# Second product of the MLP: eight load buffers, token groups of 3, 2 and 3 tiles, residual tiles reloaded in the wide groups

## The edit

The load buffers for `w2` and for the hidden values go from 4 to 8 each (`AHEAD`). The order of tiles is cut into groups of 3, 2 and 3 instead of 3, 3 and 2, so the sample matmuls now lie in a group of three tiles; after the last step four tails follow instead of three. The residual tiles are reloaded at steps 8, 10, 12, 20, 22, 72, 74 and 76 instead of at every second step from 4 to 18. The buffers move within the memory that the first product's operands leave free, so the first loads and roundings wait for other counts of `product`. The loads of the first four steps are spread over two places among the last stores, and the row of gains is loaded at step 8.

```diff
--- before.py
+++ after.py
@@ -396,10 +396,12 @@
     low_at = {B11: 0, B21: 1, B22: 2, T1: 3, T3: 4, T2: 5, T4: 6}
     quarter_of = {B11: 0, T1: 0, T3: 1, B21: 2, T4: 2, B22: 3, T2: 3}
     order_x = (B11, B21, B22, T1, T3, T2, T4)
-    groups = [(0, 3), (3, 3), (6, 2)]
+    groups = [(0, 3), (3, 2), (5, 3)]
+    AHEAD = 8
     steps = [(g, f) for g in range(3) for f in range(NF)]
     S_ALL = len(steps)
-    tail_at = {NF * (g + 1) - 1 + i: 3 * g + i for g in range(2) for i in range(3)}
+    tail_at = {NF * (g + 1) - 1 + i: groups[g][0] + i for g in range(2) for i in range(groups[g][1])}
+    reload_at = {8: 0, 10: 1, 12: 2, 20: 3, 22: 4, 72: 5, 74: 6, 76: 7}
     with Stage(nc, name) as S:
         W = S.sb("W", [P, SLOTS, 2, 512], F32R)
         raw = S.sb("raw", [P, 2, KD, 2 * P])
@@ -409,9 +411,9 @@
         first = ExitStack()
         XB = first.enter_context(nc.sbuf_tensor(f"s_{name}_XB", [P, 7, 2, 4, 512], F32R))
         first.close()
-        w2b = S.sb("w2b", [P, 4, D])
-        hraw = S.sb("hraw", [P, 4, 3 * P])
+        hraw = S.sb("hraw", [P, AHEAD, 3 * P])
         hh, hl = (S.sb(n, [P, 2, 3 * P], F32R) for n in ("hh", "hl"))
+        w2b = S.sb("w2b", [P, AHEAD, D])
         w2h, w2l = (S.sb(n, [P, 3, D], F32R) for n in ("w2h", "w2l"))
         y = S.sb("y", [P, 2, D])
         junk = S.sb("junk", [P, D])
@@ -437,8 +439,8 @@
         gain_row_in, gain_col_in, stack_in = S.sem("gain_row_in"), S.sem("gain_col_in"), S.sem("stack_in")
         w1_in = [S.sem(f"w1_in{i}") for i in range(2)]
         stored = [S.sem(f"stored{i}") for i in range(CR)]
-        w2_in = [S.sem(f"w2_in{i}") for i in range(4)]
-        h_in = [S.sem(f"h_in{i}") for i in range(4)]
+        w2_in = [S.sem(f"w2_in{i}") for i in range(AHEAD)]
+        h_in = [S.sem(f"h_in{i}") for i in range(AHEAD)]
         x_in = [S.sem(f"x_in{i}") for i in range(NT)]
         meaned, rooted_in, inverted, scaled_act, scaled_dve, s_turned, turned, gained, x_high, x_summed, x_low, xs_made = (
             S.sem(s) for s in ("meaned", "rooted_in", "inverted", "scaled_act", "scaled_dve", "s_turned", "turned", "gained",
@@ -483,22 +485,22 @@
 
             def load_w2(s):
                 f = s % NF
-                if s < 4:
+                if s < AHEAD:
+                    sp.wait_ge(product, N - (5 if s < 3 else 4 if s < 7 else 3))
+                else:
+                    sp.wait_ge(low2, s - AHEAD + 1)
+                if s - AHEAD >= 2 * NF:
+                    sp.wait_ge(sample_used, (s - AHEAD - 2 * NF) // 2 + 1)
+                sp.dma_start(w2b[:, s % AHEAD], w2v[:, f, :]).then_inc(w2_in[s % AHEAD], 16)
+
+            def load_h(s):
+                g, f = steps[s]
+                if s < AHEAD:
                     sp.wait_ge(product, N - 6)
                 else:
-                    sp.wait_ge(low2, s - 3)
-                if s - 4 >= 2 * NF:
-                    sp.wait_ge(sample_used, (s - 4 - 2 * NF) // 2 + 1)
-                sp.dma_start(w2b[:, s % 4], w2v[:, f, :]).then_inc(w2_in[s % 4], 16)
-
-            def load_h(s):
-                g, f = steps[s]
-                if s < 4:
-                    sp.wait_ge(product, N - 5)
-                else:
-                    sp.wait_ge(low_h, s - 3)
+                    sp.wait_ge(low_h, s - AHEAD + 1)
                 t0, n = groups[g]
-                sp.dma_start(hraw[:, s % 4, 0:n * P], G.hd[f, :, t0 * P:(t0 + n) * P]).then_inc(h_in[s % 4], 16)
+                sp.dma_start(hraw[:, s % AHEAD, 0:n * P], G.hd[f, :, t0 * P:(t0 + n) * P]).then_inc(h_in[s % AHEAD], 16)
 
             for p in range(PAIRS):
                 if p + 2 < PAIRS:
@@ -513,18 +515,24 @@
                     sp.wait_ge(activated, q + 1)
                     sp.dma_start(G.hd[2 * p + f, :, half * 512:(half + 1) * 512], cr[:, q % CR]).then_inc(stored[q % CR], 16)
                     if p == PAIRS - 1 and j == 0:
-                        for s in range(4):
+                        for s in range(2):
+                            load_h(s)
                             load_w2(s)
+                    if p == PAIRS - 1 and j == 1:
+                        for s in range(2, 4):
                             load_h(s)
+                            load_w2(s)
             for j in range(CR):
                 sp.wait_ge(stored[j], 16 * len(range(j, 4 * PAIRS, CR)))
             sp.wait_ge(s_squared, PAIRS)
-            sp.dma_start(gB[:], bc(gain.rearrange("(o n) -> o n", o=1), [P, D])).then_inc(gain_row_in, 16)
             for s in range(4, S_ALL):
                 load_w2(s)
                 load_h(s)
-                if s % 2 == 0 and s < 20:
-                    t = s // 2 - 2
+                if s == AHEAD:
+                    sp.wait_ge(product, N)
+                    sp.dma_start(gB[:], bc(gain.rearrange("(o n) -> o n", o=1), [P, D])).then_inc(gain_row_in, 16)
+                if s in reload_at:
+                    t = reload_at[s]
                     sp.dma_start(G.x[:, t, :], G.xd[:, t, :]).then_inc(x_in[t], 16)
             sp.wait_ge(gain_row_in, 16)
 
@@ -619,7 +627,7 @@
                 for q in range(2):
                     for n in range(2):
                         o = 64 * q + 32 * n
-                        ins = nc.tensor.matmul(G.ps[o:o + NS, 2, :], hs[:, s % NF - 1 + q, :], w2b[:, (s - 1 + q) % 4, n * 512:(n + 1) * 512],
+                        ins = nc.tensor.matmul(G.ps[o:o + NS, 2, :], hs[:, s % NF - 1 + q, :], w2b[:, (s - 1 + q) % AHEAD, n * 512:(n + 1) * 512],
                                                start=(s == 2 * NF + 1), stop=(s == S_ALL - 1), tile_position=(0, o))
                 ins.then_inc(sample_used, 1)
 
@@ -658,7 +666,7 @@
 
             g, f = divmod(s, NF)
             if f == 0:
-                eng.wait_ge(tile_done, 3 * g)
+                eng.wait_ge(tile_done, groups[g][0])
             else:
                 eng.wait_ge(used, (NF - 1) * g + f)
 
@@ -701,15 +709,15 @@
                     act.wait_ge(product, N - 3)
                 else:
                     used_before(act, s - 2)
-                act.wait_ge(w2_in[s % 4], 16 * (s // 4 + 1))
-                nc.scalar.copy(w2h[:, s % 3], w2b[:, s % 4]).then_inc(high2, 1)
+                act.wait_ge(w2_in[s % AHEAD], 16 * (s // AHEAD + 1))
+                nc.scalar.copy(w2h[:, s % 3], w2b[:, s % AHEAD]).then_inc(high2, 1)
 
             def round_h(s):
                 n = groups[steps[s][0]][1] * P
                 if s >= 2:
                     used_before(act, s - 1)
-                act.wait_ge(h_in[s % 4], 16 * (s // 4 + 1))
-                nc.scalar.copy(hh[:, s % 2, 0:n], hraw[:, s % 4, 0:n]).then_inc(high_h, 1)
+                act.wait_ge(h_in[s % AHEAD], 16 * (s // AHEAD + 1))
+                nc.scalar.copy(hh[:, s % 2, 0:n], hraw[:, s % AHEAD, 0:n]).then_inc(high_h, 1)
 
             def tail(t):
                 if t >= 2:
@@ -798,10 +806,9 @@
                     tail(tail_at[s])
                 if s - 1 in tail_at:
                     square_x(tail_at[s - 1])
-            tail(6)
-            tail(7)
-            tail(8)
-            for t in range(6, 9):
+            for t in range(5, 9):
+                tail(t)
+            for t in range(5, 9):
                 square_x(t)
 
         @block.vector
@@ -864,13 +871,15 @@
                 nc.vector.scalar_tensor_tensor(out=c, in0=c, scalar=0.0, in1=c, op0=ALU.max, op1=ALU.mult).then_inc(activated, 1)
 
             def low_w2(s):
+                if s == 0:
+                    dve.wait_ge(product, N - 2)
                 dve.wait_ge(high2, s + 1)
-                nc.vector.tensor_tensor(w2l[:, s % 3], w2b[:, s % 4], w2h.bitcast(F32)[:, s % 3], ALU.subtract).then_inc(low2, 1)
+                nc.vector.tensor_tensor(w2l[:, s % 3], w2b[:, s % AHEAD], w2h.bitcast(F32)[:, s % 3], ALU.subtract).then_inc(low2, 1)
 
             def rest_of_h(s):
                 n = groups[steps[s][0]][1] * P
                 dve.wait_ge(high_h, s + 1)
-                nc.vector.tensor_tensor(hl[:, s % 2, 0:n], hraw[:, s % 4, 0:n], hh.bitcast(F32)[:, s % 2, 0:n],
+                nc.vector.tensor_tensor(hl[:, s % 2, 0:n], hraw[:, s % AHEAD, 0:n], hh.bitcast(F32)[:, s % 2, 0:n],
                                         ALU.subtract).then_inc(low_h, 1)
 
             def tail(t):
```

## What the kernel has to compute

```python
def sq_relu_mlp(xn, w1, w2):                    # w1: 1024 x 4096, w2: 4096 x 1024
    return jnp.square(jax.nn.relu(xn @ w1)) @ w2

for l in range(DEPTH):                          # DEPTH = 2
    ...                                         # mixer and cross attention
    xp = xp + rmsnorm(sq_relu_mlp(rmsnorm(xp, g[4]), w_ff1[l], w_ff2[l]), g[5])
    xs = xs + rmsnorm(sq_relu_mlp(rmsnorm(xs, g[4]), w_ff1[l], w_ff2[l]), g[5])
```

## Baseline

| | |
|---|---|
| time, median of 3 runs | 3717.67 us |
| profiled execution | 3724.84 us, span 3723.0 us |
| TensorE matmul busy | 3300.7 us (89%) |
| VectorE busy | 1864.7 us (50%) |
| ScalarE busy | 1420.7 us (38%) |
| second product, idle of TensorE before matmuls of L179 | 111.5 us in all, 107.3 us of it ended by `s_mlp_hl` of VectorE (L873) |
| ScalarE cast of `w2`, L705 | 192 times, mean 1049 ns |
| VectorE subtraction for `w2`, L868 | 192 times, mean 1225 ns |
| load of 512 KB of `w2`, issue to landing | median 4.0 us, 192 times |

### One profiled run, no edit

How to read it: one execution, slowest core, us unless ns; L and a number is a source line. 1 busy time by engine, 2 the same in 40 slices (tenths; PEclk the granted TensorE clock), 3 DMA queues, 4 the chain that set the end, 5 groups by cost and what they waited for, 6 DMA issues and landing times. The chain is left out here.

```text
span 3723.0 us, 43104 instructions
## 1 busy us (share of the span) xinstructions
PE 3300.7 (89%) x16243; PEld 2429.1 (65%) x16243; DVE 1864.7 (50%) x3389; ACT 1420.7 (38%) x2593; POOL 156.2 (4%) x168
## 2 busy tenths in 40 slices
PE   8879988877988999999967999988888999999975
PEld 6724643455775777788744777676776777788743
DVE  5667996533435755544423341075435655544422
ACT  6454644632435422234422431263436322234422
POOL 0020110041000000000000000011000000000000
PEclk9989998998999999999988999998998999999987
DMA  3122112074122232375432111102122223375433
GB/s 102 25 69 77 40 49 100 13 247 160 35 91 85 79 106 91 115 242 173 138 112 75 60 35 35 35 6 74 35 91 85 94 91 102 128 228 174 141 105 112
DMA packets 212145, 358.66 MB, mean 96 GB/s; under 512 B 40807, under 2 KB 128591, under 8 KB 211940
## 3 DMA queue, kind: packets, MB, share of 16 engines
q1 hardware_dynamic: 200164, 313.96, 26.4%
q0 software_dynamic: 11776, 41.95, 3.4%
HBM read 303.42 MB, written 52.13 MB: 96 GB/s over the span
## 5 line engine op out<-in xcount | busy, mean ns | idle before, releaser
L179 PE MATMUL ps<-s_mlp_w2l,s_mlp_hh 128*128 128x512 f32 x1024 | 425.5, 415 | 111.5 <-DVE s_mlp_hl L873 107.3
L868 DVE TENSOR_TENSOR s_mlp_w2l<-s_mlp_w2b,s_mlp_w2h 128x1024 fp32r<-128x1024 f32 x192 | 235.2, 1225 | 544.1 <-ACT s_mlp_w2h L705 544.1
L705 ACT CAST s_mlp_w2h<-s_mlp_w2b 128x1024 fp32r<-128x1024 f32 x192 | 201.5, 1049 | 605.2 <-PE ps L181 311.2
L181 PE MATMUL ps<-s_mlp_w2h,s_mlp_hh 128*128 128x512 f32 x1024 | 419.1, 409 | 0.0
L180 PE MATMUL ps<-s_mlp_w2h,s_mlp_hl 128*128 128x512 f32 x1024 | 418.0, 408 | 0.0
L179 PE MATMUL ps<-s_mlp_XB,s_mlp_W 128*128 128x512 f32 x896 | 364.9, 407 | 12.1 <-DVE s_mlp_W L840 12.1
L181 PE MATMUL ps<-s_mlp_XB,s_mlp_W 128*128 128x512 f32 x896 | 356.2, 398 | 0.0
L180 PE MATMUL ps<-s_mlp_XB,s_mlp_W 128*128 128x512 f32 x896 | 353.9, 395 | 0.0
L179 PEld LDWEIGHTS ps<-s_mlp_w2l,s_mlp_hh 128*128 128x128 f32 x1024 | 203.2, 198 | 194.9 <-DVE s_mlp_w2l L868 121.9
L181 PEld LDWEIGHTS ps<-s_mlp_w2h,s_mlp_hh 128*128 128x128 f32 x1024 | 203.4, 199 | 45.2
L180 PEld LDWEIGHTS ps<-s_mlp_w2h,s_mlp_hl 128*128 128x128 f32 x1024 | 204.2, 199 | 41.8
(11 more groups left out here) (590 smaller groups left out, 6253.4 us busy)
## 6 DMA issues: line engine op xcount, KB each, us to landing
s_mlp_w2b<-w_ff SPq DMA_DIRECT2D x192, 512.0 KB, 4.0
s_mlp_raw<-w_ff SPq DMA_DIRECT2D x32, 1024.0 KB, 5.9
hidden_scratch<-x SPq DMA_DIRECT2D x128, 256.0 KB, 2.0
s_mlp_hraw<-hidden_scratch SPq DMA_DIRECT2D x128, 192.0 KB, 3.1
x_kb<-cache_mem_k SPq DMA_DIRECT2D x16, 512.0 KB, 7.5
x_vb<-cache_mem_v SPq DMA_DIRECT2D x2, 4096.0 KB, 20.6
x_scratch<-x SPq DMA_DIRECT2D x16, 512.0 KB, 2.6
x<-x_scratch SPq DMA_DIRECT2D x16, 512.0 KB, 4.3
```

The costliest lines, as they stand in the source:

```text
L179: nc.tensor.matmul(out, ah, bl, start=first, stop=False, skip_group_check=True)
L181: return nc.tensor.matmul(out, ah, bh, start=False, stop=last, skip_group_check=True)
L705: nc.scalar.copy(w2h[:, s % 3], w2b[:, s % 4]).then_inc(high2, 1)
L868: nc.vector.tensor_tensor(w2l[:, s % 3], w2b[:, s % 4], w2h.bitcast(F32)[:, s % 3], ALU.subtract).then_inc(low2, 1)
```

## A guess before measuring

TensorE was taken to set the pace in the second product, kept full only by groups of three tiles. 77 us less there, minus about 2 and 1 us, gave 74 us per MLP, 148 in both: 3570 us, range 3553 to 3596.

## On the chip

New time over old: 0.9641, so faster.

The changed kernel took 3585.72 us (median of 4 runs, 3581.34 to 3589.05) against 3719.11 us for the kernel before, run beside it (median of 4, 3717.34 to 3720.66). The ratio is 0.9641, with a 95% interval of 0.9624 to 0.9657: 133 us less. The profiled execution of the changed kernel took 3589.05 us, with a span of 3587.2 us.

What follows compares the result with a forecast made beforehand.

Steps and rivals of the forecast that it cites:

- TensorE idled 3.7 us in every pair of steps of the last group: Last group, second product: w2 buffers free only after the sample matmuls; TensorE idle 3.72 us, 16 times per MLP.
- the load's round trip: Last group: load issued at 3527.60, TensorE resumes at 3534.16; eight buffers let loads run steps ahead, off the path.
- the new order's times: Second product in groups of 3, 2 and 3: 131 + 96 + 149 = 376 us, against 453 us before.
- the low clock: Last group: clock 0.82 to 0.84, about half the matmuls after each gap low; goes when the round trips leave the path.
- the new group of two tiles: Middle group of the second product: 3.0 us per step, limited by roundings for the next step, 96 us in all.
- The prediction's strongest way to a slower kernel: Middle group's 0.3 us stalls hold the clock low through both later groups; about 3930 us; slower given 0.02.
- The first group: First group of three tiles in the second product: 131 us, the same before and after the change.
- the later first subtraction: Second product: the first subtraction comes later and gives back about 1 us per MLP.
- The fourth tail after the last step: End of the second product: four tails instead of three give back about 2 us per MLP.
- 77 us per second product: Each second product goes from 453 us to 376 us, 77 us less, before what is given back.
- 148 us in all: Whole kernel: 74 us saved per MLP, 148 us in both.
- the last: New last group of three tiles: 131 us plus 16 sample blocks of 1.1 us, about 149 us.

## Afterwards

### Why the prediction was right, and which terms were off

**The cause.** The prediction said that before the change TensorE idled 3.7 us in every pair of steps of the last group, since a w2 buffer came free only after the sample matmuls, and that eight buffers would end it. This was right but for the count: the trace shows the gap, 3.7 us on average, in 14 of the 16 pairs and not in all. With four buffers, and the sample matmuls made to read another tile so that nothing held the w2 buffers for them (which leaves out the computing of the sample rows), the kernel took 3562.8 us and not 3717.6. With eight buffers alone it took 3573.4 us. The main cause of the measured 133 us is that the loads of the last group no longer wait for the sample matmuls: the pair of steps there took 12.44 us before, and takes 6.66 us with eight buffers in the same order of groups. In the new order, where the last group has three tiles, the pair takes 13.3 us with four buffers and 9.39 us with eight.

**What the prediction left out.** It took the load's round trip as the limit. The gap needs a second condition beside the late load, the order in which ScalarE and VectorE work: the hidden values of the next step lay in their buffer, but their rounding stood behind a w2 rounding that waited for its load. With that order turned and nothing else, four buffers and the old groups gave 3563.1 us, 154 us less than before. The load still went out only after the sample matmuls, but no longer stopped the next step. Taking away either condition, the late load or the order, ends nearly the whole loss: the last group, 186.8 us before, took 107.2 us without the hold and 106.8 us with the order turned. By the Trainium skill's page "PSUM — Partial Sum Buffer", section "Engine vs sequencer instructions", the queues of ScalarE and VectorE are strictly first in, first out. The trace agrees: with the new order of groups and four buffers a cast of loaded hidden values started at 3550.28 us, right behind a w2 cast that had waited until 3549.33 us for its load.

**The groups of 3, 2 and 3.** The prediction added up the new order's times without saying what the order brings. Alone, with four buffers, it brought 17 us (3700.8 us), as a step of three tiles (a wide step, 4.1 us) doesn't cover the 6.6 us until the next step's hidden values are ready either. On top of the eight buffers it cost about 12 us: with these the old order took 3573.4 us (3569.9 to 3574.1) and the new one 3585.7 us (3581.3 to 3589.1), and the same 3585.7 us (3582.6 to 3588.1) with the reloads of the residual tiles put back. The 95% intervals of the ratios to the kernel before, 0.9596 to 0.9628 and 0.9624 to 0.9657, just meet. The second products of the first and second MLP took 377.2 and 375.5 us in the old order against 381.4 and 381.0, and the fourth tail adds 1.8 us per MLP. In the old order the narrow steps (two tiles) share a group with the blocks of sample matmuls, which give the roundings time; in the new order they stand alone and wait for them. Two of them then take 5.83 us, and 5.44 us when the hidden values are rounded first.

**The low clock.** The prediction said that the low clock would go with the gaps. This was right: the granted clock of the last group rose from 0.84 to 1.00, while TensorE's busy share rose from 73% to nearly 100%. (With eight buffers and the old order, where the group is the same as before, it is 1.00 too.) Its price can be read from the pairs: 12.44 - 6.66 = 5.78 us, of which about 3.8 us are the gap (3.7 us of idle time after a matmul that is shown 0.16 us longer than the distance to the next), so an estimate of 2 us per pair, 28 us per MLP over 14 pairs, is what the matmuls at the lower of the two levels cost. At full clock the main matmuls start every 0.23 us. In the kernel before they were at the lower level at once when TensorE resumed at 3521.95 us, and 1.5 us after it resumed at 3534.16 us:

```profile
3536.10 0.63 PE L180 MATMUL ps<-s_mlp_w2h,s_mlp_hl 128*128 128x512 f32 x1
...
3536.53 0.63 PE L181 MATMUL ps<-s_mlp_w2h,s_mlp_hh 128*128 128x512 f32 x1
```

Here they start every 0.43 us. About 7 of the 24 in a pair do. Shorter gaps drew the low clock too: with four buffers and the new order of groups they were 2.24 to 2.64 us long, and the granted clock of the last group was 0.87.

**The middle group.** The prediction gave the new group of two tiles 96 us, 3.0 us per step, bound by the roundings. It took 95.9 us, and with the hidden values rounded first 89.5 us, so the limit was the one named. But the exact figure is partly luck, as its make-up is another. Its first three steps took 11.7 us (3311.88 to 3323.54) and not 9, since the tails of the group before run on VectorE ahead of the roundings; the other 29 took 84.2 us (to 3407.77), 2.90 us each. Two long instructions of a tail stand ahead of a `w2` subtraction here:

```profile
3315.25 1.28 DVE L900 SCALAR_TENSOR_TENSOR s_mlp_y<-ps,st,s_mlp_g 128x1024 f32<-128x1024 f32 x1
3316.57 1.23 DVE L904 TENSOR_TENSOR x<-x,s_mlp_y 128x1024 f32<-128x1024 f32 x1
3317.72 1.22 DVE L877 TENSOR_TENSOR s_mlp_w2l<-s_mlp_w2b,s_mlp_w2h 128x1024 fp32r<-128x1024 f32 x1
```

These lines of TensorE's timeline in the changed kernel are the first matmuls of such steps:

```profile
3315.29 0.47 PE L179 MATMUL ps<-s_mlp_w2l,s_mlp_hh 128*128 128x512 f32 x1 [0.53 <-DVE s_mlp_hl L882]
3319.41 0.47 PE L179 MATMUL ps<-s_mlp_w2l,s_mlp_hh 128*128 128x512 f32 x1 [1.11 <-DVE s_mlp_hl L882]
3323.54 0.47 PE L179 MATMUL ps<-s_mlp_w2l,s_mlp_hh 128*128 128x512 f32 x1 [1.14 <-DVE s_mlp_hl L882]
...
3335.21 0.47 PE L179 MATMUL ps<-s_mlp_w2l,s_mlp_hh 128*128 128x512 f32 x1
...
3341.04 0.47 PE L179 MATMUL ps<-s_mlp_w2l,s_mlp_hh 128*128 128x512 f32 x1
```

After the first step of 3.41 us two follow of 4.12 and 4.13 us, each ending in a gap that the subtraction of the hidden values ends; later two steps take 5.83 us, with waits too short for an entry of their own. The prediction's strongest way to a slower kernel was that these waits draw the clock low. They did not: the granted clock of this group was 1.00.

**The first group, the term that was mis-sized.** The prediction gave the first group 131 us, as before; it took 135.9 us (136.1 us in the first MLP). The change spreads the first four loads over two places, and so the third w2 load goes out only at 3176.22 us, 0.2 us after the product has begun; in the kernel before it went out 10.4 us ahead of that (3232.19 us, with the first matmul at 3242.55). From the timeline of the changed kernel:

```profile
3176.22 0.45 SPq L494 DMA_DIRECT2D s_mlp_w2b<-w_ff  x1
```

```profile
3180.79 1.04 ACT L713 CAST s_mlp_w2h<-s_mlp_w2b 128x1024 fp32r<-128x1024 f32 x1 [8.92 <-DMA s_mlp_w2b<-w_ff]
3181.74 0.51 ACT L720 CAST s_mlp_hh<-s_mlp_hraw 128x384 fp32r<-128x384 f32 x1
...
3183.70 0.47 PE L179 MATMUL ps<-s_mlp_w2l,s_mlp_hh 128*128 128x512 f32 x1 [3.43 <-DVE s_mlp_hl L882]
```

The cast of the third step's w2 waits for that load until 3180.79, the second step's hidden values stand behind it, and TensorE idles 3.43 us (3.7 us in the first MLP). The low clock follows this gap too: from the window 3183.70 to 3189.50 us, with a granted clock of 0.71, the second step takes 5.78 us and not 4.08, another 1.7 us. With the hidden values rounded first, and the third load as late (0.2 us after the product's start), there was no such gap: the first group took 130.6 us and the kernel 3560.4 us. The prediction put 1 us per MLP at the later first subtraction, and nothing at the later third load. No run put the loads back alone.

**The ends.** The fourth tail after the last step was put at 2 us per MLP; the stretch after the last matmul grew by 1.8 us at the end of the kernel.

**The sum.** The prediction's 77 us per second product was 73.6 and 71.1 us. Its 148 us in all was 133 us by the medians: 3585.7 us and not 3570, within the range of 3553 to 3596. The middle group (95.9 us for 96) and the last (149.2 us to the start of its last matmul, for 149) came out at their size. The first group is the miss: 4.9 and 5.1 us too long, 10 us for both MLPs, of which the prediction had allowed 2 us by its term for the first subtraction. Of the other 7 us, 4.8 us lie ahead of the first second product in the profiled execution, in stages that the change leaves alone, and are no larger than what executions of one kernel differ by (3581 to 3589 us).

### What to carry to other kernels

When an engine waits for a load, look at what stands behind that wait in its own order: work whose data are already there should go first, since here two turned lines on each of two engines were worth 154 us with four buffers, and twice the buffers with a new order of groups 133 us. A small consumer that reads a load buffer last (here eight short matmuls in every second step) sets the start of the next load for everybody: with it four buffers left a gap of 3.7 us per pair of steps, without it four were enough. And when a change has several parts, price each alone: here the buffers gave everything, and beside them the place of the reloads gave nothing and the order of the groups cost about 12 us. With the hidden values rounded first even the eight buffers are hardly needed: 3563.1 us with four and the old groups, 3560.4 us with eight and the new ones.

### What was unexpected

Rounding the hidden values first, in the kernel before, was underrated even as a test: 3570 to 3610 us were expected, with a rest of under 1 us of idle time per pair, and 3563 us were measured, with a busy TensorE (95.39 us of 97) at clock 1.00. A pair of narrow steps with its samples, 6.6 to 6.7 us, is just long enough for a load of 512 KB, its cast and its subtraction (3495.90 to 3502.00 us, 6.1 us).

The time of the 512 KB load did not follow the DMA share. It was 3.57 to 3.71 us from issue to landing in the chain of the kernel before, and a median of 4.0 us over all 192 loads both before and after. In windows of the second MLP the median was 4.2 us in the last group before, at a DMA share of 0.30; after the change it was 4.5 us in the first group and 3.8 us in the middle group, both at 0.71, and 5.2 us in the last, at 0.42. What sets this difference is open. The median of the 192 KB loads of hidden values rose from 3.1 to 4.1 us. The Trainium skill's page "DMA: Bandwidth & Descriptors", section "Anatomy of one DMA — SWDGE (gpsimd) path", fits 2.0 us plus the bytes at 436 GB/s for transfers issued by GpSimd; for 512 KB that would be an estimate of 3.2 us. The 3.57 to 3.71 us seen here, issued by SyncE, are a little above it.
